# A mixture of experts in blocks of 32 slots in place of 64, with products in four column tiles

### What does this kernel compute?

```python
def run_block(args):
    xb, e = args
    hid = jax.nn.silu(xb @ w_gate[e]) * (xb @ w_up[e])   # 1024 -> 512
    return hid @ w_down[e]                               # 512 -> 1024

ys = lax.map(run_block, (xs, blk_expert)).reshape(n_slots, D)
out = jnp.zeros((T + 1, D), jnp.float32).at[slot_tok].add(
    ys.astype(jnp.float32) * slot_gate[:, None])[:T]
```

### What does the change do?

A block has 32 slots. Gate and up products go to four column tiles of 32: the two halves of up in partitions 0 to 63, the two halves of gate in 64 to 127, 256 columns each, with the contraction as the outer loop; the down product goes to four tiles of 32 by 256 columns. The Silu and the hidden product follow when all four are done, in two pieces of 128 columns, and the next block's transposes now stand ahead of both hidden transposes. Rows are fetched four blocks ahead into a ring of four tiles in the last part of `x_tok`; GpSimd copies each into the row tile that TensorE reads. Results go to four slots and GpSimd stores them. Gain and shift are two instructions over all columns in place of eight. The rows of `x_tok` that lie under the ring are reloaded when the ring is done.

```diff
-BLOCK = P // 2
+BLOCK, QUARTER = P // 4, D // 4
+RING = 4
 SLOT_BLOCKS = 2 * S // BLOCK + EXPERTS
-TABLE_ROWS = SLOT_BLOCKS + 1
+TABLE_ROWS = SLOT_BLOCKS + 4 * RING
...
-        idx = sb("idx", [BLOCK, 1], U32)
+        idx = sb("idx", [BLOCK, RING], U32)
+        ring = [k.x_tok[0:BLOCK, TT - RING + i, :] for i in range(RING)]
         xg, xT = sb("xg", [BLOCK, D]), sb("xT", [P, KC, BLOCK])
-        sg, hid = sb("sg", [BLOCK, 2, FFN // 2]), sb("hid", [BLOCK, 2, FFN // 2])
-        hidT, y = sb("hidT", [P, FC, BLOCK]), sb("y", [P, HALF])
+        sg, hid = sb("sg", [2 * BLOCK, FFN // 2]), sb("hid", [2 * BLOCK, FFN // 2])
+        hidT, y = sb("hidT", [P, FC, BLOCK]), sb("y", [P, RING * QUARTER])
         xt_ps = k.ps("m_xt", [P, KC, BLOCK], ctx=ctx)
-        gu_ps = [k.ps(f"m_gu{i}", [P, FFN], ctx=ctx) for i in range(2)]
-        y_ps = k.ps("m_y_ps", [P, HALF], ctx=ctx)
+        gu_ps, y_ps = k.ps("m_gu", [P, HALF], ctx=ctx), k.ps("m_y_ps", [P, HALF], ctx=ctx)
         ht_ps = [k.ps(f"m_ht{i}", [P, HALF], ctx=ctx) for i in range(2)]
-        x_in, idx_ready, xt_done, xt_sb, gu_done, sg_done, hid_done, ht_done, ht_sb, y_done, y_read, y_stored = (
-            k.sem(f"m_{n}") for n in ("x_in", "idx_ready", "xt_done", "xt_sb", "gu_done", "sg_done", "hid_done",
-                                      "ht_done", "ht_sb", "y_done", "y_read", "y_stored"))
+        (idx_ready, x_copied, xt_done, xt_gained, xt_sb, gu_done, sg_done, hid_done, ht_done, ht_sb, y_done, y_read,
+         y_free) = (k.sem(f"m_{n}") for n in ("idx_ready", "x_copied", "xt_done", "xt_gained", "xt_sb", "gu_done",
+                                              "sg_done", "hid_done", "ht_done", "ht_sb", "y_done", "y_read", "y_free"))
+        x_in, y_stored = ([k.sem(f"m_{n}{i}") for i in range(RING)] for n in ("x_in", "y_stored"))
         turn = k.sem("m_turn")
         k.y_stored, k.turn = y_stored, turn
         order_out = k.sem("m_order_out")
-        g_rows, u_rows = slice(BLOCK, P), slice(0, BLOCK)
+        tile = lambda j: slice(j * BLOCK, (j + 1) * BLOCK)
+        up_rows, gate_rows = slice(0, 2 * BLOCK), slice(2 * BLOCK, P)
+        piece = lambda i: slice(i * P, (i + 1) * P)
+        halves = [slice(i * (FFN // 2), (i + 1) * (FFN // 2)) for i in range(2)]
...
-            sp.wait_ge(x_in, 16)
+            sp.wait_ge(x_in[0], 16)
             load_gate(k, sp, 2)
             load_up(k, sp, 2)
             sp.wait_ge(k.x_stored, 16 * TT)
-            sp.dma_start(k.x_tok[:, :, :], k.first_dram.rearrange("(q p) d -> p q d", p=P)).then_inc(k.x_natural, 16)
+            natural = k.first_dram.rearrange("(q p) d -> p q d", p=P)
+            sp.dma_start(k.x_tok[:, 0:TT - RING, :], natural[:, 0:TT - RING, :]).then_inc(k.x_natural[0], 16)
...
+            blocks = end(sp, EXPERTS - 1)
+            sp.wait_ge(gu_done, 4 * blocks)
             stage(7)
+            rounds = (blocks + 6) >> 2
+            sp.wait_ge(x_copied, rounds * RING)
+            for i in range(RING):
+                sp.wait_ge(x_in[i], rounds * 16 + 16)
+            sp.sem_inc(turn, 1)
+            sp.dma_start(k.x_tok[:, TT - RING:TT, :], natural[:, TT - RING:TT, :]).then_inc(k.x_natural[1], 16)
...
-            def fetch(n, column):
-                nc.gpsimd.tensor_copy(idx[:, :], column).then_inc(idx_ready, 1)
+            rounds = (blocks + 6) >> 2
+
+            def fetch(i, n):
+                nc.gpsimd.tensor_copy(idx[:, i:i + 1], k.slot_token[:, n:n + 1] if isinstance(n, int)
+                                      else k.slot_token[:, bass.ds(n, 1)]).then_inc(idx_ready, 1)
                 pool.wait_ge(idx_ready, n + 1)
                 pool.sem_inc(turn, 1)
                 nc.gpsimd.indirect_dma_start(
-                    out=xg[:, :], out_offset=None, in_=k.normed_dram,
-                    in_offset=bass.IndirectOffsetOnAxis(ap=idx[:, 0:1], axis=0)).then_inc(x_in, 16)
+                    out=ring[i], out_offset=None, in_=k.normed_dram,
+                    in_offset=bass.IndirectOffsetOnAxis(ap=idx[:, i:i + 1], axis=0)).then_inc(x_in[i], 16)
+
+            def hand_on(i, n, turned):
+
+                pool.wait_ge(x_in[i], 4 * n - 4 * i + 16)
+                pool.wait_ge(xt_done, turned)
+                pool.sem_inc(turn, 1)
+                nc.gpsimd.tensor_copy(xg[:, :], ring[i]).then_inc(x_copied, 1)
+                pool.wait_ge(x_copied, n + 1)
+                fetch(i, n + RING)
+
+            def store(i, n, written):
+
+                pool.wait_ge(y_read, written)
+                pool.sem_inc(turn, 1)
+                pool.dma_start(k.slot_out[bass.ds(n * BLOCK, BLOCK), :].rearrange("r (j c) -> j r c", j=4),
+                               y[:, i * QUARTER:(i + 1) * QUARTER]).then_inc(y_stored[i], 16)
 
             for n in range(4):
                 pool.wait_ge(k.normed_stored[n], 16 * TT // 4)
-            fetch(0, k.slot_token[:, 0:1])
-            with pool.Fori(1, blocks + 1) as n:
-                pool.wait_ge(xt_done, n)
-                fetch(n, k.slot_token[:, bass.ds(n, 1)])
+            pool.wait_ge(k.x_stored, 16 * TT)
+            for i in range(RING):
+                fetch(i, i)
+            pool.sem_inc(y_free, 2)
+            for i in range(RING):
+                hand_on(i, i, i + 1)
+            store(0, 0, 2)
+            for i in range(RING):
+                hand_on(i, RING + i, RING + i + 1)
+                if i >= 2:
+                    pool.wait_ge(y_stored[i - 2], 16)
+                pool.sem_inc(y_free, 1)
+                store((i + 1) % RING, RING + i - 3, RING + i - 1)
+            with pool.Fori(2, rounds) as g:
+                for i in range(RING):
+                    n = g * RING + i
+                    hand_on(i, n, n + 1)
+                    pool.wait_ge(y_stored[(i + 2) % RING], g * 16 - 16 + 16 * (i // 2))
+                    pool.sem_inc(y_free, 1)
+                    store((i + 1) % RING, n - 3, n - 1)
...
         def _(pe):
+            pe.sem_inc(xt_done, 1)
+
             def X(n):
-                pe.wait_ge(x_in, 16 * n + 16)
+                pe.wait_ge(x_copied, n + 1)
                 pe.sem_inc(turn, 1)
                 for c in range(KC):
                     last = nc.tensor.transpose(xt_ps[:, c, :], xg[:, c * P:(c + 1) * P],
@@ -1484,33 +1533,28 @@
 
             def GU(n, e):
                 pe.wait_ge(xt_sb, n + 1)
-                for i in range(2):
-                    cols = slice(i * (FFN // 2), (i + 1) * (FFN // 2))
-                    for c in range(KC):
-                        g = nc.tensor.matmul(gu_ps[i][g_rows, 0:FFN // 2], lhsT=xT[:, c, :],
-                                             rhs=k.wg[e % WEIGHT_SLOTS][:, c, cols], start=c == 0, stop=c == KC - 1)
-                        u = nc.tensor.matmul(gu_ps[i][u_rows, 0:FFN // 2], lhsT=xT[:, c, :],
-                                             rhs=k.wu[e % WEIGHT_SLOTS][:, c, cols], start=c == 0, stop=c == KC - 1)
-                    g.then_inc(gu_done, 1)
-                    u.then_inc(gu_done, 1)
+                for c in range(KC):
+                    for j, (w, i) in enumerate(((k.wu, 0), (k.wu, 1), (k.wg, 0), (k.wg, 1))):
+                        last = nc.tensor.matmul(gu_ps[tile(j), 0:FFN // 2], lhsT=xT[:, c, :],
+                                                rhs=w[e % WEIGHT_SLOTS][:, c, halves[i]], start=c == 0, stop=c == KC - 1)
+                        if c == KC - 1:
+                            last.then_inc(gu_done, 1)
 
             def H(n, i):
                 pe.wait_ge(hid_done, 2 * n + i + 1)
                 pe.sem_inc(turn, 1)
-                for c in range(FC // 2):
-                    last = nc.tensor.transpose(ht_ps[i][:, c * BLOCK:(c + 1) * BLOCK], hid[:, i, c * P:(c + 1) * P],
-                                               k.const("ident")[0:BLOCK, 0:BLOCK])
-                last.then_inc(ht_done, 1)
+                nc.tensor.transpose(ht_ps[i][:, 0:2 * BLOCK], hid[:, i * P:(i + 1) * P],
+                                    k.const("ident")[0:2 * BLOCK, 0:2 * BLOCK]).then_inc(ht_done, 1)
 
             def Y(n, e):
                 pe.wait_ge(y_read, n + 1)
                 pe.wait_ge(k.d_in[e % WEIGHT_SLOTS], 16 * (e // WEIGHT_SLOTS + 1))
                 for c in range(FC):
-                    if c % (FC // 2) == 0:
-                        pe.wait_ge(ht_sb, 2 * n + c // (FC // 2) + 1)
-                    for half in range(2):
-                        last = nc.tensor.matmul(y_ps[half * BLOCK:(half + 1) * BLOCK, :], lhsT=hidT[:, c, :],
-                                                rhs=k.wd[e % WEIGHT_SLOTS][:, c, half * HALF:(half + 1) * HALF],
+                    if c % 2 == 0:
+                        pe.wait_ge(ht_sb, 2 * n + c // 2 + 1)
+                    for j in range(4):
+                        last = nc.tensor.matmul(y_ps[tile(j), 0:QUARTER], lhsT=hidT[:, c, :],
```

(78 more changed lines are left out.)

### What did one profiled run look like?

The page is one execution under the profiler, slowest core; times in us unless marked ns, Lnnn a source line. Parts: engine busy times, 40 slices in busy tenths (PEclk is TensorE's granted clock), DMA queues, the critical chain, the costliest instruction groups (busy, mean ns, idle before and its releaser), DMA issues. The chain is left out here.

```text
span 2688.0 us, 38899 instructions
## 1 busy us (share of the span) xinstructions
PE 2438.2 (91%) x14919; PEld 1267.4 (47%) x14919; DVE 1630.9 (61%) x2819; ACT 1036.7 (39%) x1597; POOL 661.3 (25%) x676
## 2 busy tenths in 40 slices
PE   4999995998799999399989998798999999999999
PEld 3556544554455555245434444344444444444444
DVE  7787776222223223557497999844765757747863
ACT  6111453121112222555464648713533524614620
POOL 2011020000000000332254522100731712703702
PEclk8999897999999999699899999899999999999999
DMA  8786658899999998320002319643002002020133
GB/s 246 199 290 167 232 172 285 318 391 388 384 390 377 383 349 333 122 72 24 32 24 71 110 71 199 155 171 118 9 1 102 9 20 83 9 83 28 63 118 126
DMA packets 207370, 451.87 MB, mean 168 GB/s; under 512 B 103600, under 2 KB 113200, under 8 KB 198768
## 3 DMA queue, kind: packets, MB, share of 16 engines
q1 hardware_dynamic: 171344, 368.02, 39.6%
q10 hardware_dynamic: 25696, 48.93, 5.2%
q0 software_dynamic: 10176, 32.78, 4.2%
HBM read 371.86 MB, written 58.94 MB: 160 GB/s over the span
## 5 line engine op out<-in xcount | busy, mean ns | idle before, releaser
L1490 PE MATMUL m_gu<-conv_y,m_xT 128*64 128x256 f32 x1024 | 233.6, 387 | 17.2 <-DMA arena<-in_moe_w_up 14.9
L2728 POOL TENSOR_TENSOR group_words<-group_words 128x1024 f16<-128x1024 f16 x64 | 149.8, 2361 | 373.3 <-PE i_pj L144 364.1
L1597 DVE TENSOR_TENSOR m_hid<-m_sg,m_gu 64x256 f32<-64x256 f32 x96 | 39.6, 412 | 319.8 <-ACT m_sg L1541 319.8
L1492 PE MATMUL m_gu<-arena,m_xT 128*64 128x256 f32 x1024 | 233.6, 388 | 0.0
L1492 PEld LDWEIGHTS m_gu<-arena,m_xT 128*64 128x64 f32 x1024 | 143.1, 140 | 73.8 <-issue 15.4
L1512 PE MATMUL m_y_ps<-arena,m_hidT 128*64 128x512 f32 x768 | 175.4, 598 | 0.0
L1541 ACT ACT_TABLE_LOAD x48 | 61.6, 1283 | 293.2 <-issue 293.2
L1490 PEld LDWEIGHTS m_gu<-conv_y,m_xT 128*64 128x64 f32 x1024 | 143.0, 140 | 35.3 <-issue 24.6
L142 PE MATMUL i_pj<-hT,group_words 128*128 128x512 f16 x384 | 146.5, 381 | 13.3 <-DVE group_words L357 7.6
L142 PE MATMUL s_pj<-hT,arena 128*128 128x512 f16 x368 | 141.6, 385 | 14.1 <-issue 14.0
L143 PE MATMUL i_pj<-hT,group_words 128*128 128x512 f16 x384 | 146.5, 382 | 0.0
(11 more groups left out here) (628 smaller groups left out, 6463.8 us busy)
## 6 DMA issues: line engine op xcount, KB each, us to landing
arena<-in_moe_w_down SPq DMA_DIRECT2D x32, 2048.0 KB, 24.4
conv_y<-in_moe_w_gate SPq DMA_DIRECT2D x22, 2048.0 KB, 17.0
arena<-in_moe_w_up SPq DMA_DIRECT2D x22, 2048.0 KB, 23.9
hT<-in_moe_w_gate SPq DMA_DIRECT2D x10, 2048.0 KB, 15.9
hT<-in_moe_w_up SPq DMA_DIRECT2D x10, 2048.0 KB, 21.6
x_tok<-in_ada_w ACTq DMA_DIRECT2D x8, 2048.0 KB, 12.2
slot_out<-m_y ACTq DMA_DIRECT2D x96, 128.0 KB, 8.1
arena<-in_w_gates SPq DMA_DIRECT2D x23, 512.0 KB, 4.1
```

Of the source, the lines that this page charges most:

```text
L1490: g = nc.tensor.matmul(gu_ps[i][g_rows, 0:FFN // 2], lhsT=xT[:, c, :], rhs=k.wg[e % WEIGHT_SLOTS][:, c, cols], start=c == 0, stop=c == KC - 1)
L1492: u = nc.tensor.matmul(gu_ps[i][u_rows, 0:FFN // 2], lhsT=xT[:, c, :], rhs=k.wu[e % WEIGHT_SLOTS][:, c, cols], start=c == 0, stop=c == KC - 1)
L1597: nc.vector.tensor_tensor(hid[:, i, :], sg[:, i, :], gu_ps[i][u_rows, 0:FFN // 2], ALU.mult) \
L2728: return tuple(k.nc.gpsimd.tensor_tensor(k.y_U[:, t % 2, n], k.adt_parts[:, n, t, heads].unsqueeze(2).to_broadcast([P, HPG, P]), k.upto16. ...
```

### How fast was the old version?

| | |
|---|---|
| time, median of 3 runs (range) | 2694.79 us (2691.94 to 2696.42) |
| the profiled execution's span | 2688.0 us |
| TensorE / VectorE / ScalarE / GpSimd busy | 91% / 61% / 39% / 25% of the span |
| transposes of the first block / last down product starts | 466.8 us / 1071.0 us |
| DMA rate in the slices of 67 us from 538 us to 941 us | 391, 388, 384, 390, 377, 383 GB/s |
| TensorE's waits for up weights in the experts, 560 to 1080 us | 14.9 and 7.4 us |
| first gather of results waited for the last store | 19.2 us |

### What did the forecast say?

Products were taken to bound the stage from 467 to 1075 us, with weight transfers close behind. A 30 us gain in the stage less 5 us at its end gave about 25 us: 2668 us, range 2625 to 2730.

### Did it help?

Run time stayed within half a per cent, up by 0.39%.

The changed kernel took 2703.66 us (median of 10 runs, 2698.82 to 2706.24) against 2692.67 us for the kernel before (10 runs, 2688.12 to 2697.10): a ratio of 1.0039, 95% interval 1.0030 to 1.0048. It is 11.0 us slower. The profiled execution spans 2702.1 us.

A forecast was written before the change was run, and what follows sets the result against it.

The forecast's parts named there:

- Products: Gate, up and down products in the expert loop: 6.9 us a block of 32 slots, 80 blocks, 552 us against 569.
- strongest way to a slower kernel: TensorE cannot feed four column tiles: 256 ns per four, 7.7 us a block, about 2725 us; slower had chance 0.30.
- The loop's gain: The expert stage takes 570 us in place of 600, a gain of 30 us.
- a floor of 550 us for the transfers: In the expert stage, 214 MB of weights, rows and other transfers take 550 us at 390 GB/s.
- the allowance of 20 us above the floor: The expert stage was taken as 570 us against 550 us of transfers, since experts of few blocks wait for weights.
- The end: At the stage's end, GpSimd's queue of padding fetches and the last store cost some 5 us more.
- The prediction's own bound for GpSimd: In the expert loop, GpSimd's copy, fetch and store take under 6 us a block, just hidden.

### Why was the prediction wrong?

The kernel became slower because GpSimd's queue runs on behind the last expert, and because the loop in front of it gained too little to pay for that. GpSimd copies, fetches and stores padding blocks, the last of them at 1083.8 us, 16.6 us behind the last result product at 1067.2 us; the next stage begins at 1088.7 us, 21.5 us behind that product instead of 3.1. With the padding work alone taken out the kernel took 2695.6 us, 8.1 us less than the 2703.7 us of the change and 1.0010 times (1.0000 to 1.0019) the kernel before, and the first sum of the next stage came at 1086.2 us as before (1086.6), not at 1098.6. That the delay is GpSimd's time and not the transfers' shows where the changed kernel loaded fewer weights: with the transfers mostly idle (share 0.27) the last padding store still came 16.6 us and the next stage 21.3 us behind the last product.

**Products: right.** The prediction put a block of 32 slots at 6.9 us and their number at 80, 552 us against 569 for blocks of 64. It is 6.87 us and 78 blocks, 536 us. Its strongest way to a slower kernel, that TensorE couldn't feed four column tiles, did not occur.

**The loop's gain: mis-sized.** The prediction took 30 us off a stage of 600, which would then end 20 us above a floor of 550 us for the transfers. From the first result product to the last, 590.0 us became 585.8, and the last product came 7.6 us earlier. The 77 steps cost 77 x 6.87 = 529 us, 28 us less than 47 x 11.85 = 557 us before, but what the steps took beyond that grew from 33 to 57 us. In the changed kernel 37.1 us of it are TensorE's waits for weights (23.2 us before). Most of the rest, by an estimate from the granted clock, goes with TensorE's lower clock level behind such waits: after one of 9.0 us, 64 products took 6.30 us in place of 3.66, and from 545 to 770 us the granted clock was 0.88 of 2.4 GHz, 0.95 before. With three quarters of the down weights left out from the fourth expert on, the changed kernel fell by 43.0 us and the old one by 28.1 us, so the added time is due to the weights.

The step that failed is the allowance of 20 us above the floor. The prediction had named the mechanism, that experts of few blocks wait for weights and experts of many don't catch up, but its floor lets the transfers run at 390 GB/s from the start. They don't: the fourth expert's weights are asked for when the first expert is through. That expert's rows fill six blocks of 32, 6 x 6.87 = 41.2 us, where three blocks of 64 took 35.6; the request went out at 512.1 us instead of 503.5, and from 470 to 515 us the transfers moved 158 GB/s instead of 284. Part of that difference is the 2 MB of old rows, moved to the stage's end. That this late start makes the added waits is argued from these rows; no run asked for the weights earlier. For a well-filled expert small blocks are slower, 13.7 us per 64 slots against 11.86; they win by less padding alone, 2496 slots against 3072.

**The end: mis-sized.** The prediction charged 5 us for GpSimd's padding and its last store, from no row. From the last product to the next stage's first sum took 31.4 us instead of 11.8, 19.6 more. Each padding step costs GpSimd 3.86 us (from 1076.12 to 1079.98 us), and four of them stand between the last product and the end of its work. The prediction's own bound for GpSimd, under 6 us a block, would have allowed up to 24 us for four. The 2 MB of rows reloaded at the start of the next stage may have a small part: the first sum followed the first gather by 8.3 us, 6.8 before.

The sum in the trace is 7.6 us gained by the loop against 19.6 lost behind it, 12.0 us slower; the medians say 11.0. Between that and the 25 us of gain forecast lie 37 us, 22 of them in the loop and 15 at the end. By these numbers either miss alone would have left the kernel no slower: an estimated 10 us faster with the loop's gain as forecast, 3 us with the end as forecast.

**What stays of the loop's gain without the padding: nothing that the runs resolve.** With the padding gone the loop ends 8.7 us before the old one, and the next stage's first sum still comes at the same time. The last store is then the limit: it landed 8.0 us after issue on GpSimd's queue. With the last two stores issued by ScalarE the loop ended at 1064.3 us and the next stage began 2.1 us later, yet its first gather waited for the store until 1082.7 us, and the kernel took 2691.8 us, 1.0001 times (0.9992 to 1.0010) the kernel before. Transfers were full in that time (share 0.95 to 1.02 from 1060 to 1080 us). In the old kernel with fewer down weights, where the share was 0.80 from 1000 to 1050 us, the first gather came 4.7 us behind the last product. That transfers hold the end of this stage, once the padding is gone, whatever the products take, fits these runs. It is not shown: no run took away the token weights, or the 2 MB of rows that the change reloads there and that landed at 1079.9 us in the run with ScalarE's stores. Nor was the padding taken out together with the weights, which would show what small blocks are worth where transfers don't bind. Nor is it known why the kernel without padding is 3.4 us above the one before, a ratio whose interval begins at 1.0000: in its trace the first 230 us of the next stage run at the same times as before, and the rest is in stages that the change doesn't touch.

The Trainium skill, Trainium Kernel Development and Optimization, section Key Constraints, says that transfers issued from SyncE, ScalarE and GpSimd run on the same 16 engines. The store that ScalarE issued and that landed 17 us later among full transfers agrees.

### What carries over to other kernels?

Before products are made faster, read the transfer share of the same stretch: where both are near full, as here from 545 to 770 us (share 1.02), time taken from one came back as waits for the other, and with the waits came stretches at TensorE's lower clock. A ring that fetches ahead has an epilogue; count its steps behind the last real block, one by one, at the price of the engine that does them, and end it at the data's own count. (The run without padding had the count written in; one that reads it from the data wasn't made.) Halving a block was worth here only the padding that it removed, less what a full expert then cost more.

### What did the runs show of the hardware?

Four column tiles of 32 ran as evenly as two of 64: 64 instructions in 3.66 us, one group of four each 215 ns, where a pair had taken the same. The Trainium skill, TensorEngine Tiling (Array Packing), section Overview, gives up to 4 times for a dimension of 32 or less, against up to 2 times for 64; for these float32 products the trace agrees with the step from two to four, since four tiles of 256 columns passed in the time of two; no run here shows the step from one tile to two.

VectorE slowed down beside GpSimd's copies, off the path here. The addition of the shift reads two tiles from SBUF. It took 0.82 us in the steady loop, while a row copy ran; the product by the gain just ahead, which reads PSUM, kept its 0.41 us. At the last block of the changed kernel the addition took 0.81 us, with the copy of a padding block beside it; without the padding, where GpSimd copied nothing there, it took 0.42 us. First that one, then the steady loop:

```profile
1063.56 0.42 DVE L1609 TENSOR_TENSOR m_xT<-m_xT,row_gain 128x256 f32<-128x256 f32 x1
```

```profile
803.00 1.03 POOL L1488 COPY m_xg<-x_tok 32x1024 f32<-32x1024 f32 x1 [3.03 <-PE m_xt L1530]
803.04 0.41 DVE L1601 TENSOR_TENSOR m_xT<-m_xt,row_gain 128x256 f32<-128x256 f32 x1
...
803.48 0.82 DVE L1603 TENSOR_TENSOR m_xT<-m_xT,row_gain 128x256 f32<-128x256 f32 x1
```

The Trainium skill, GPSIMD Engine Reference, section Specifications, states that GpSimd shares its SBUF interfaces with VectorE and that VectorE's instructions with two SBUF inputs contend; the trace agrees.

A stage in which GpSimd stored last gave way to the next only when that store had landed. Without the padding the store landed at 1076.1 us and the next stage began at 1077.0; with fewer weights the last padding store landed at 1042.0 and the next stage began at 1042.9. A store on ScalarE's queue didn't hold the stage: in the kernel before the next one began at 1077.9 us, with the last store landing at 1078.9, and with the last stores moved to ScalarE it began 16 us before its first gather was released by them. Whether the chip or the program's own barrier between stages asks for this, no run shows.
